# When the four solve batches of a DeltaNet projection are loaded and stored, and when its weights are split, on one Trainium2 core

## The edit

Four things move. Loading a batch goes from GpSimd's queue to SyncE's, at fixed chunks (4, 9, 12, and behind chunk 15) and not at the block before the batch is begun. The stores of batches 0, 1 and 2 go from chunks 10, 13 and the end of the loop to chunks 9, 12 and 15, behind that chunk's own stores. In tiles 15 and later VectorE splits the next weights after the convolution, and for tiles 16 and later ScalarE issues the next weight load at block 2 of an even tile, where it was block 0. In the delta rule SyncE waits for the stored z and loads the first two z chunks and the third key/value chunk ahead of everything else in its loop.

```diff
+            def load_batch(b):
+
+                sp.wait_ge(d_stored, 64 * 4 * (b + 1))
+                if b:
+                    sp.wait_ge(x_stored, 64 * b)
+                sp.dma_start(Bd[:, :, :], s_D[b].rearrange("b c h i j -> (b c h) i j")).then_inc(bd_in, 16)
...
-            batch_stored = {10: 0, 13: 1}
+            batch_loaded, batch_stored = {4: 0, 9: 1, 12: 2}, {9: 0, 12: 1, 15: 2}
             for c in range(NC):
...
                 if c + 1 < NC:
                     load_qk(c + 1)
-                if c in batch_stored:
-                    store_batch(batch_stored[c])
                 store_blocks(c)
                 masked.wait(sp, c, 1)
                 sp.dma_start(s_PT[c], PT[:, :, :]).then_inc(pt_stored, 16)
+                if c in batch_stored:
+                    store_batch(batch_stored[c])
+                if c in batch_loaded:
+                    load_batch(batch_loaded[c])
                 if c + 2 < NC:
                     load_gb(c + 2)
-            store_batch(2)
+            load_batch(3)
...
-            delta.sync(sp, lambda: sp.wait_ge(late_stored, 16 * (TILES - QK)), lambda: store_batch(BATCHES - 1),
-                       lambda: sp.wait_ge(x_stored, 64 * BATCHES))
+            sp.wait_ge(late_stored, 16 * (TILES - QK))
+            delta.sync(sp, lambda: store_batch(BATCHES - 1), lambda: sp.wait_ge(x_stored, 64 * BATCHES))
...
-            def load_batch(b):
-
-                pool.wait_ge(d_stored, 64 * 4 * (b + 1))
-                if b:
-                    pool.wait_ge(x_stored, 64 * b)
-                pool.dma_start(Bd[:, :, :], s_D[b].rearrange("b c h i j -> (b c h) i j")).then_inc(bd_in, 16)
...
                     if q in SOLVE_AT:
                         begin_batch(SOLVE_AT[q])
-                    if q + 1 in SOLVE_AT:
-                        load_batch(SOLVE_AT[q + 1])
...
                         bank_full.wait(dve, T, n)
-                        if T >= QK - 1:
-                            split_next(T)
                         if kind(T) != "z":
                             bank_free.wait(dve, T, n)
                             convolve(T)
                         if 1 <= T <= QK:
                             scale(T - 1)
-                        if T < QK - 1:
-                            split_next(T)
+                        split_next(T)
...
-                    if n == (NB - 2 if T < QK else 0) and T % 2 == 0 and T + 2 < TILES:
+                    if n == NB - 2 and T % 2 == 0 and T + 2 < TILES:
                         act.wait_ge(w_split, T + 2)
                         act.dma_start(wraw[:, :, :], weights(T // 2 + 1)).then_inc(w_in, 16)
...
-        def sync(sp, wait_z, store_last_batch, wait_last_batch):
+        def sync(sp, store_last_batch, wait_last_batch):
...
+            for c in range(2):
+                load_z(sp, c)
+            load_kv(sp, 2)
             for c in range(-1, NC):
-                if c == 0:
-                    wait_z()
-                    for k in range(2):
-                        load_z(sp, k)
-                    load_kv(sp, 2)
```

## What the kernel has to compute

```python
def gated_delta_rule(q, k, v, g, beta):              # chunks of 64 tokens, 8 heads
    k_beta = k_c * b_c[..., None]
    a_strict = jnp.tril(jnp.einsum('nbhid,nbhjd->nbhij', k_beta, k_c) * decay, -1)
    rhs = jnp.concatenate([v_c * b_c[..., None], k_beta * jnp.exp(g_c)[..., None]], axis=-1)
    sol = lax.linalg.triangular_solve(a_strict + jnp.eye(A_CHUNK, dtype=f32), rhs,
                                      left_side=True, lower=True, unit_diagonal=True)
...
def gated_deltanet(h, w_in, conv_w, a_log, dt_bias, o_gain, w_out):
    proj = h @ w_in                                   # (2048, 1024) @ (1024, 4112)
    qkv, z, a, b = jnp.split(proj, [A_CONV_CH, A_CONV_CH + A_V, A_CONV_CH + A_V + A_HEADS], axis=-1)
    qkv = causal_dwconv_silu(qkv, conv_w)
    ...
    o = rms_norm(o, o_gain).astype(h.dtype).reshape(bsz, seq, A_V)
    return (o * jax.nn.silu(z)) @ w_out

def reference(...):     # layer 0 is the DeltaNet layer, layer 1 an attention layer; all tensors float32
    h = rms_norm(x, a_pre_g[j]) * (1 + scale) + shift
    y = gated_deltanet(h, a_w_in[j], a_conv_w[j], a_a_log[j], a_dt_bias[j], a_o_gain[j], a_w_out[j])
    x = x + gate * rms_norm(y, a_post_g[j])
    ...
    y = forgetting_attention(h, b_w_in[j], b_w_out[j], k_sh, v_sh, f_cum)
    x = x + gate * rms_norm(y, b_post_g[j])
```

## The kernel as it stood

| | |
|---|---|
| median of three executions | 3086.36 us (3077.88 to 3091.68) |
| profiled execution, own time | 3077.88 us |
| profiled execution, span | 3076.2 us |
| TensorE matmul busy | 2989.6 us, 97% |
| VectorE busy | 1748.8 us, 57% |
| ScalarE busy | 1183.4 us, 38% |
| GpSimd busy | 732.2 us, 24% |
| mean granted TensorE clock | 0.993 |

### Its profile

One profiled execution on the slowest core, in us unless ns is written; L12 is line 12 of the kernel. 1 busy time (PEld: TensorE's weight loads), 2 busy tenths in 40 slices (PEclk: granted clock), 3 DMA queues, 4 the chain that ended last, 5 costly groups with the idle time before them and its releaser, 6 DMA issues.

```text
span 3076.2 us, 39899 instructions
## 1 busy us (share of the span) xinstructions
PE 2989.6 (97%) x15140; PEld 2250.3 (73%) x15140; DVE 1748.8 (57%) x2759; ACT 1183.4 (38%) x2157; POOL 732.2 (24%) x616
## 2 busy tenths in 40 slices
PE   6999999999999998999999999999999999999998
PEld 4777778888878887888878888876555555555687
DVE  5677655667567666654222211126877777778533
ACT  5444454543335453433222112202444444445311
POOL 0011001232255541000000000002545554545300
PEclk9999999999999999999999999999999999999999
DMA  6456535776567765656434321155163443321243
GB/s 234 147 179 206 198 115 157 224 218 211 167 214 228 254 197 153 186 190 185 123 108 129 110 76 57 67 138 148 33 151 94 103 114 92 93 68 66 92 148 117
DMA packets 293870, 445.19 MB, mean 145 GB/s; under 512 B 75040, under 2 KB 188608, under 8 KB 286480
## 3 DMA queue, kind: packets, MB, share of 16 engines
q1 hardware_dynamic: 261392, 357.36, 39.2%
q0 software_dynamic: 16048, 69.30, 7.2%
q10 hardware_dynamic: 16240, 15.99, 1.8%
HBM read 291.49 MB, written 150.95 MB: 144 GB/s over the span
## 4 chain that ended last, share of the span: by engine, by line
PE 57%; ACTq 1%; DVE 1%; ACT 1%; issue 1%; POOL 0%; DMA 0%; DVEq 0%; SPq 0%; POOLq 0%
PE at_ps L1998 8%; PE at_ps L2049 6%; PE at_ps L1901 6%; PE at_ps L2036 6%; PE at_ps L1902 6%; PE at_ps L1903 6%; PE at_ps L1980 5%; PE at_ps L1983 4%; PE at_ps L1966 3%; PE at_ps L1914 2%; PE at_ps L1916 2%; PE at_ps L1915 2%; ACTq L2502 1%; PE at_ps L2012 1%; ACT at_probs L2599 1%
## 5 line engine op out<-in xcount | busy, mean ns | idle before, releaser
L2599 ACT ACTIVATE at_probs<-at_ps 128x512 f32<-128x512 f32 (+3 forms) x640 | 331.6, 534 | 338.4 <-PE at_ps L1983 271.8
L2223 DVE TENSOR_REDUCE at_partial<-at_ps 128x1 f32<-128x512 f32 (+3 forms) x640 | 370.8, 605 | 140.9 <-PE at_ps L1966 108.9
L113 PE MATMUL pa_y<-pa_h_high,pa_w_high 128*128 128x512 f32 x992 | 396.1, 399 | 0.0
L115 PE MATMUL pa_y<-pa_h_high,pa_w_low 128*128 128x512 f32 x992 | 392.4, 396 | 0.0
L114 PE MATMUL pa_y<-pa_h_low,pa_w_high 128*128 128x512 f32 x992 | 392.4, 396 | 0.0
L1678 POOL TENSOR_TENSOR at_plain<-at_plain,at_probs 128x512 f32<-128x512 f32 (+3 forms) x256 | 310.6, 1213 | 224.3 <-ACT at_probs L2599 208.2
L1901 PE MATMUL at_ps<-at_h_high,at_w_high 128*128 128x512 f32 x768 | 299.6, 390 | 1.0 <-DVE at_w_low L2152 0.9
L1903 PE MATMUL at_ps<-at_h_high,at_w_low 128*128 128x512 f32 x768 | 298.9, 389 | 0.0
L1902 PE MATMUL at_ps<-at_h_low,at_w_high 128*128 128x512 f32 x768 | 298.8, 389 | 0.0
L1980 PE MATMUL at_ps<-at_h_low,at_h_high 67*128 67x512 f32 (+3 forms) x640 | 260.4, 407 | 12.3 <-ACT at_probs L2599 12.0
L1983 PE MATMUL at_ps<-at_h_low,at_h_high 128*128 128x512 f32 (+3 forms) x640 | 252.8, 395 | 0.0
(11 more groups left out here) (360 smaller groups left out, 5114.0 us busy)
## 6 DMA issues: line engine op xcount, KB each, us to landing
at_h_low<-s_Q SPq DMA_DIRECT2D x96, 256.0 KB, 7.2
pa_sq<-s_r POOLq DMA_DIRECT2D x16, 1024.0 KB, 5.0
s_qkv<-pa_acc POOLq DMA_DIRECT2D x16, 1024.0 KB, 7.1
pa_sil<-s_qkv SPq DMA_DIRECT2D x16, 1024.0 KB, 5.6
dr_kv<-s_qkv SPq DMA_DIRECT2D x16, 1024.0 KB, 8.7
s_Q<-at_parts SPq DMA_DIRECT2D x64, 256.0 KB, 4.1
at_h_high<-s_K SPq DMA_DIRECT2D x32, 512.0 KB, 5.7
pa_wraw<-in_a_w_in_dram ACTq DMA_DIRECT2D x15, 1024.0 KB, 7.7
```

Source lines behind the costliest of these rows:

```text
L113: nc.tensor.matmul(out, w_high[:, k], h_high[:, k], start=k == 0, stop=False)
L115: ins = nc.tensor.matmul(out, w_low[:, k], h_high[:, k], start=False, stop=k == KC - 1)
L2223: reduced.done(v.tensor_reduce(partial[:, u % 2, h * NQ + sub, grp:grp + 1], rough[:, j % 3, 0:width], AX.X, ALU.max))
L2599: probs_ok.done(a.activation(probs[:, R % 2, t, h, off:BLK], logits[:, l % 3, off:BLK], ACT.Exp))
```

## Timing with the edit

Change in run time: +0.78%.

The changed kernel took 3106.19 us (median of 11 executions, 3091.21 to 3118.22) against 3078.51 us (3072.07 to 3091.68) for the kernel before on the same chip: ratio 1.0078, 95% interval 1.006 to 1.0096. It is slower by 0.8%, where a gain of 8 to 9 us, 0.3%, was forecast. The median of the kernel before over 11 executions is 8 us lower than the 3086.36 us of three executions from which the forecast was reckoned.

The account below looks back on a forecast made before the run. TensorE was taken to bound the projection, so only its waits count. Removing 5.71 + 0.83 us of waits and about 2 us of matmuls, 8 to 9 us from 3086.36 us, gave 3078 us, between 3069 and 3091.

Parts of the forecast that it names:

- The earlier z loads remove no wait of TensorE: Delta rule: loading z earlier was said to take away no TensorE wait, so it was given no gain.
- The later weight load and split move inside slack: Projection: VectorE waited 4 to 10 us before most value-tile splits; a convolution is about 9 of a tile's 25 us.
- A gain of 5.71 + 0.83 us, and about 2 us in the matmuls behind: Where the delta rule takes over: two TensorE waits go and the matmuls behind run faster, 8 to 9 us, 0.3%.
- Batch 3 can begin some 20 us earlier: End of projection: storing batch 1 and loading batch 2 a chunk earlier lets batch 3 begin some 20 us earlier.
- The strongest way to the other side: Chunks 9 and 12: SyncE's batch work delays keys, two or three TensorE stalls of about 8 us, about 3103 us; chance 0.07.

## Afterwards

### Why the prediction was wrong

**The main cause.** The change put waits ahead of transfers that TensorE needed sooner, in queues that run in the order written. The largest: in the delta rule SyncE first waits for the last z tile to be stored, 11.5 us, and only then loads the third chunk's blocks. VectorE stands 15.21 us for those blocks, and TensorE 6.94 us for a copy that stands behind in VectorE's order. With that order alone put back in the changed kernel the 6.94 us wait was gone and the ratio to the kernel before fell from 1.0078 to 1.0040. The other half is the late weight load together with the batch part, which stall TensorE for 2.71 and 5.59 us in the projection. With the weight part alone put back the ratio was 1.0056.

**"The earlier z loads remove no wait of TensorE": true, and the step that failed.** The prediction put the move at nothing because it takes no wait away; what it adds was not asked. The last z tile comes from the last projection block, so its store cannot land until well behind the projection's end; in the changed kernel the z loads went out at 899.4 us, 14 us after it. Everything that now stood behind this wait was held by it too. Of the kernels that were run, the four with the early wait took 297.9 to 298.8 us from the projection's end to the delta rule's last norm matmul, the two with the batch part and the old order 290.1 and 290.8 us. The term that was put at nothing is about 8 us there.

**"The later weight load and split move inside slack": wrong.** The slack was read from VectorE's waits of 4 to 10 us for a tile's end ahead of most splits of value tiles. What was missed are two tiles, 18 and 24, in which VectorE splits freshly loaded weights directly ahead of a chunk's decay products (its scaling of key products for TensorE). In tile 18 there was no slack in the kernel before either: the split had already waited for the weights themselves.

```profile
532.61 0.69 DVE L598 CAST pa_w_high<-pa_wraw 128x1024 fp32r<-128x1024 f32 x1 [3.04 <-DMA pa_wraw<-in_a_w_in_dram]
```

In the changed kernel VectorE stood 7.3 us in two waits for weights (3.06 us near 550 us, 4.20 us near 710 us), each just ahead of the decay products. The first became a wait of 2.71 us of TensorE; the second pushed back all of chunk 9, the batch store behind it in SyncE's queue, and the keys of chunk 11 behind that. With the weight loads alone put back the projection took 778.6 us, against 786.2 us in the changed kernel and 775.2 us before. The weight part alone in the kernel before gave a ratio of 1.0026.

**A gain of 5.71 + 0.83 us, and about 2 us in the matmuls behind, where the delta rule takes over: the mechanism was right, the size was not.** TensorE had waited 5.71 us there for VectorE, which was still inverting the last batch, and this wait went. The 0.83 us wait just before it stayed, as it is for ScalarE and not for VectorE. The batch part alone shortened the stretch behind the projection by 4.5 us, where 8 to 9 were forecast (a wait of 1.5 us was left of the 5.71, and smaller ones for copies came beside it), lengthened the projection by 1.8 us, and its time did not change (ratio 0.9995, 0.9978 to 1.0012).

**"Batch 3 can begin some 20 us earlier": it began about 5 us earlier.** Seen from the projection's last matmul, VectorE's first elimination of batch 3 began 15.6 us ahead before (858.28 against 873.9 us) and 21.0 us ahead after (864.03 against 885.0 us). Loading batch 2 sooner bought little, since GpSimd begins a batch behind other work of its own: ahead of batch 2 it now waited 12.16 us for ScalarE's decay rows, and ScalarE had just stood 8.33 us for the store of a z tile. Batch 2 so began only some 4.5 us earlier, counted the same way (74.0 against 69.5 us ahead of the projection's last matmul). Batch 3 follows it as before: its load goes out behind chunk 15's blocks and batch 2's store, and both stand behind VectorE's elimination of batch 2.

**The strongest way to the other side named the right kind of mechanism and, at 3103 us, nearly the time; it got 0.07.** That way was: SyncE stores and loads batches ahead of later keys, and TensorE stalls two or three times for about 8 us. Keys of a later chunk did come late behind a batch's store, but in the profiled execution only once, 5.59 us and about 3.4 us at a lower clock, not two or three times 8 us. The issue of the store, put at 8.69 us, took 2.93 and 3.91 us at chunks 9 and 12. When that one was taken away, by sending batch 0's store behind the keys, a smaller one of 1.97 us came up at the next batch, and the time fell by only 4 us in 3106 (ratios 1.0071 and 1.0078, intervals overlapping). The z wait and the late weights were not foreseen, so that this number was near is partly luck.

**The clock was counted only where a wait went away.** The two longest new waits, 5.59 and 6.94 us, are followed by matmuls at a lower granted clock: 0.84 in 740 to 760 us and 0.76 in 900 to 920 us. Behind the one of 2.71 us it stayed at 1.00. The Trainium skill, "TensorE: Matmul & The Clock Gate", "What's actually happening", says that activity releases the throttle and that the default is the slower clock; the trace agrees, the clock being 0.99 and 1.00 in the windows ahead of these two waits and lower behind them. Over all runs, time multiplied by 1 minus the mean granted clock averages 39.5 us in the changed kernel (32 runs) and 24.7 us in the kernel before (34 runs, taken with the experiments), and what is left 3064.7 and 3056.3 us. Counted this way, some 15 of 23 us are clock and some 8 us are not.

**What stays open.** The medians are further apart than the waits and the clock just behind them explain: through the end of the delta rule the profiled executions differ by 13.7 us. The remaining 8.1 us are lower clock in attention instructions that are the same in both. This loss between 2060 and 2160 us varied among the eight profiled executions of this study from 1.8 to 12.0 us, without order by what had been changed, so that it may be chance there. Over all runs the mean clock is nevertheless lower in the changed kernel (0.987 against 0.992), and here there is an order. Time multiplied by 1 minus the mean clock averages 22.3 us with the batch part alone and 24.7 us in the kernel before, 30.4 us with the weight part alone, 33.0 us in the changed kernel without the early z wait, 36.1 and 36.7 us in it without the weight part and without the late weight loads alone, 39.2 us in it with batch 0's store behind the keys, and 39.5 us in it as it is (6 to 34 runs each). So the loss grows with the parts that stall TensorE. In which stretches it grows, beyond those right behind the waits, no run isolated.

### What to carry to other kernels

For every transfer or wait that is moved forward in an in-order queue, list what now stands behind it and when each of those is first needed: a wait costs its followers, not only itself. The slack of a load has to be read at the first engine that touches the data, in every tile and not in most, and at what stands behind it in the same engine's order. When several parts of a change share such queues, time them alone and together: here the batch part was neutral alone, but with the late weights the projection grew by 12.5 us, where the two alone added 1.8 and 2.7 us. The early z loads were never timed alone in the kernel before.

### What the runs showed of the hardware

VectorE's eliminations slow down while GpSimd works through its products. In the changed kernel a step over 240 elements took 1.38 us beside GpSimd's line 1074, whose instructions took 1.45 us each, against 0.41 us in the kernel before with GpSimd idle. The kernel before, then the changed kernel's VectorE, then its GpSimd at the same time:

```profile
822.27 0.41 DVE L710 TENSOR_TENSOR pa_X<-pa_X,pa_prod 128x240 f32<-128x240 f32 x1
```

```profile
877.39 1.38 DVE L707 TENSOR_TENSOR pa_prod<-pa_Bd,pa_X 128x240 f32<-128x240 f32 x1
878.81 1.38 DVE L710 TENSOR_TENSOR pa_X<-pa_X,pa_prod 128x240 f32<-128x240 f32 x1
```

```profile
877.06 1.45 POOL L1074 TENSOR_TENSOR dr_T<-dr_MT,dr_mask 128x512 f32<-128x512 f32 x1
878.47 1.45 POOL L1074 TENSOR_TENSOR dr_R<-dr_M,dr_mask 128x512 f32<-128x512 f32 x1
```

The starts of the two alternate, one VectorE step for one GpSimd instruction. The Trainium skill, "SBUF — State Buffer", "SBUF: two separate sides", says that of a VectorE operation with two SBUF inputs and a GpSimd operation that reads SBUF the one that starts first holds a shared port pair for its whole instruction, while the other is blocked; the trace agrees, with 1.38 us beside 1.45 us.

Behind waits of nearly the same length the clock fell in some executions and not in others. At the wait near 550 us for VectorE's decay products, the 16 matmuls behind it took 2.10 us in the changed kernel (wait of 2.71 us), 3.42 us where batch 0's store had been moved behind the keys (2.71 us), and 3.65 us where the z loads stood at their old place again (3.07 us). The granted clock of 540 to 560 us was 1.00, 0.91 and 0.93 in the three.

The same program's executions differ by nearly as much as the change costs: 3091.2 to 3120.4 us for the changed kernel, with mean granted clocks from 0.992 down to 0.982 among its 32 runs, the longer time with the lower clock. Differences of a few us between kernels were therefore read from stages of the traces, and totals only with their intervals.
